# Row pitch of 288 columns for the scaled activations and their residues, and another column split of the gate-rank products

**Profiler page.** The page is one execution under the profiler, slowest core; times in us unless marked ns, Lnnn a source line. Parts: engine busy times, 40 slices in busy tenths (PEclk is TensorE's granted clock), DMA queues, the critical chain, the costliest instruction groups (busy, mean ns, idle before and its releaser), DMA issues.

```text
span 1601.2 us, 32321 instructions
## 1 busy us (share of the span) xinstructions
PE 1555.5 (97%) x12500; PEld 1507.2 (94%) x12500; DVE 1050.0 (66%) x1636; ACT 804.2 (50%) x1296; POOL 106.4 (7%) x137
## 2 busy tenths in 40 slices
PE   7999999999999999999999799999999999999998
PEld 5999999999998899999988579999999999999998
DVE  4578756666656567775558757666567786576654
ACT  4566545444453456564345546444355754454442
POOL 1000011000210000000220000000110000200000
PEclk9999999999998999999999899999999999999999
DMA  5444555555564348886667615555554445555553
GB/s 191 157 160 135 162 181 184 183 183 177 165 196 140 126 146 264 290 278 206 240 235 277 239 61 179 182 183 171 193 189 159 146 149 182 185 177 179 179 178 103
DMA packets 268085, 292.66 MB, mean 183 GB/s; under 512 B 6068, under 2 KB 260404, under 8 KB 267982
## 3 DMA queue, kind: packets, MB, share of 16 engines
q1 hardware_dynamic: 264860, 283.32, 53.5%
q0 software_dynamic: 2544, 7.83, 1.4%
q10 hardware_dynamic: 578, 0.08, 0.0%
HBM read 282.99 MB, written 8.22 MB: 182 GB/s over the span
## 4 chain that ended last, share of the span: by engine, by line
PE 89%; DVE 4%; ACT 3%; DMA 2%; issue 1%; SPq 0%; POOL 0%; DVEq 0%; POOLq 0%; ACTq 0%
PE banks L498 26%; PE banks L500 26%; PE banks L502 26%; ACT whi L464 2%; DVE wlo L472 1%; PE banks L965 1%; PE banks L2088 1%; PE banks L1449 1%; PE banks L956 1%; DMA raw<-in_w_in_c 1%; PE banks L519 1%; PE banks L2222 0%; DMA raw<-in_w_in_b 0%; PE banks L2259 0%; DMA raw<-in_w_in_a 0%
## 5 line engine op out<-in xcount | busy, mean ns | idle before, releaser
L464 ACT ACTIVATE whi<-raw 128x1024 fp32r<-128x1024 f32 (+1 forms) x480 | 500.7, 1044 | 628.3 <-PE banks L502 542.5
L472 DVE TENSOR_TENSOR wlo<-raw,whi 128x1024 fp32r<-128x1024 f32 (+1 forms) x480 | 580.7, 1211 | 340.6 <-ACT whi L464 340.2
L498 PE MATMUL banks<-xh,whi 128*128 128x264 f32 x2560 | 742.5, 290 | 5.2 <-DVE xl L620 4.4
L500 PE MATMUL banks<-xl,whi 128*128 128x264 f32 x2560 | 728.0, 284 | 0.0
L502 PE MATMUL banks<-xh,wlo 128*128 128x264 f32 x2560 | 727.4, 284 | 0.0
L498 PEld LDWEIGHTS banks<-xh,whi 128*128 128x128 f32 x2560 | 485.3, 190 | 9.3 <-DVE xl L620 5.3
L500 PEld LDWEIGHTS banks<-xl,whi 128*128 128x128 f32 x2560 | 485.6, 190 | 0.8 <-issue 0.5
L502 PEld LDWEIGHTS banks<-xh,wlo 128*128 128x128 f32 x2560 | 482.7, 189 | 0.0
L498 PE MATMUL banks<-acth,whi 128*128 128x264 f32 x1216 | 346.2, 285 | 1.5 <-DVE actl L1707 1.5
L500 PE MATMUL banks<-actl,whi 128*128 128x264 f32 x1216 | 345.4, 284 | 0.0
L502 PE MATMUL banks<-acth,wlo 128*128 128x264 f32 x1216 | 345.1, 284 | 0.0
(11 more groups left out here) (325 smaller groups left out, 1080.0 us busy)
## 6 DMA issues: line engine op xcount, KB each, us to landing
raw<-in_w_up SPq DMA_DIRECT2D x88, 1024.0 KB, 4.9
raw<-in_w_in_a SPq DMA_DIRECT2D x48, 1024.0 KB, 5.0
raw<-in_w_down SPq DMA_DIRECT2D x32, 1024.0 KB, 5.0
raw<-in_w_out_a SPq DMA_DIRECT2D x24, 1024.0 KB, 5.0
raw<-in_w_down SPq DMA_DIRECT2D x16, 768.0 KB, 4.3
raw<-in_w_in_b SPq DMA_DIRECT2D x12, 1024.0 KB, 5.1
raw<-in_w_in_c SPq DMA_DIRECT2D x12, 1024.0 KB, 5.2
states<-in_state_gla SPq DMA_DIRECT2D x8, 512.0 KB, 6.2
```

What stands on the lines that cost most here:

```text
L464: act.activation(whi[:, slot, 0:k, side], raw[:, slot, 0:k, side], ACT.Copy)\
L472: dve.tensor_tensor(wlo[:, slot, 0:k, side], raw[:, slot, 0:k, side], whi[:, slot, 0:k, side].bitcast(F32), ALU.subtract)\
L498: pe.matmul(bank[:, 0:TOK], whi[:, slot, c, side], rh[:, c0 + c, :], start=(c0 + c == 0), stop=False)
L500: pe.matmul(bank[:, 0:TOK], whi[:, slot, c, side], rl[:, c0 + c, :], start=False, stop=False)
```

**Timings so far.**

| what | value |
|---|---|
| time, median of 3 | 1595.71 us (1594.8 to 1595.91) |
| span of the profiled execution | 1601.2 us |
| instructions | 32321 |
| TensorE busy | 1555.5 us, 97% of the span, 12500 matmuls |
| VectorE busy | 1050.0 us, 66% |
| ScalarE busy | 804.2 us, 50% |
| GpSimd busy | 106.4 us, 7% |
| TensorE's share of the chain that ended last | 89% |
| granted TensorE clock, 300 to 400 us | 1.00 |

**Reference program.**

```python
def gla_mixer(h, s0, w_in, w_gate, b_gate, gn, w_out):
    ...
    q, k, v, g, gl = jnp.split(h @ w_in, [dq, 2 * dq, 2 * dq + dv, 2 * dq + 2 * dv], axis=-1)
    log_a = jax.nn.log_sigmoid((gl @ w_gate + b_gate).astype(jnp.float32)) / GLA_GATE_NORM
    ...
xp = xp + mp                                                    # every layer, and the same for xs
xp = xp + swiglu(rms_norm(xp, norm_ffn[i]), w_up[i], w_down[i])
```

**Patch.** The rows of `xh` and `xl` get a pitch of 288 columns (1152 bytes) in place of 264 (1056 bytes). All their other readers and writers still use 264 columns of each row. GpSimd clears the 24 columns behind each row of `xl` at the start. The gate-rank products of each chunk are reordered: the one with `xl` comes first and streams 288 columns, the one with `xh` 264, and that with `rank_lo` is cut in two, 256 and 8 columns. Tiles laid out behind `xl` move up by 1536 bytes.

```diff
+ROW = 288
...
-        xh = sb("xh", [P, DC, TOK], F32R)
-        xl = sb("xl", [P, DC, TOK], F32R)
+        xh = sb("xh", [P, DC, ROW], F32R)
+        xl = sb("xl", [P, DC, ROW], F32R)
...
-                pe.matmul(bank[:, 0:TOK], whi[:, slot, c, side], rh[:, c0 + c, :],
+                pe.matmul(bank[:, 0:TOK], whi[:, slot, c, side], rh[:, c0 + c, 0:TOK],
...
         def pool_setup(pool):
+            pool.memset(xl[:, :, TOK:ROW].bitcast(F32), 0.0).then_inc(pads_cleared, 1)
...
                     pe.wait_ge(gate_landed, 32)
                     w(pe, "rank")
+                    pe.wait_ge(pads_cleared, 1)
                     for c in range(DC):
-                        for k, (weight, moving) in enumerate(((rank_hi, xh), (rank_hi, xl), (rank_lo, xh))):
-                            mm = pe.matmul(ps[7][0:RANK, 0:TOK], weight[:, c, :], moving[:, c, :],
-                                           start=(c == 0 and k == 0), stop=(c == DC - 1 and k == 2))
+                        pe.matmul(ps[7][0:RANK, 0:ROW], rank_hi[:, c, :], xl[:, c, :], start=(c == 0),
+                                  stop=False, skip_group_check=True)
+                        pe.matmul(ps[7][0:RANK, 0:TOK], rank_hi[:, c, :], xh[:, c, 0:TOK], start=False,
+                                  stop=False, skip_group_check=True)
+                        pe.matmul(ps[7][0:RANK, 0:SEQ], rank_lo[:, c, :], xh[:, c, 0:SEQ], start=False,
+                                  stop=False, skip_group_check=True)
+                        mm = pe.matmul(ps[7][0:RANK, SEQ:TOK], rank_lo[:, c, :], xh[:, c, SEQ:TOK], start=False,
+                                       stop=(c == DC - 1), skip_group_check=True)
                     gla_t.did(mm, "gl")
```

More of the change, by code:

```diff
@@ L332, in build @@
         table_landed = sem("table_landed")
+        pads_cleared = sem("pads_cleared")
         ones_done = sem("ones_done")
@@ L497, in tile_mms @@
             for c in chunks:
-                pe.matmul(bank[:, 0:TOK], whi[:, slot, c, side], rh[:, c0 + c, :],
+                pe.matmul(bank[:, 0:TOK], whi[:, slot, c, side], rh[:, c0 + c, 0:TOK],
                           start=(c0 + c == 0), stop=False)
-                pe.matmul(bank[:, 0:TOK], whi[:, slot, c, side], rl[:, c0 + c, :],
+                pe.matmul(bank[:, 0:TOK], whi[:, slot, c, side], rl[:, c0 + c, 0:TOK],
                           start=False, stop=False)
-                mm = pe.matmul(bank[:, 0:TOK], wlo[:, slot, c, side], rh[:, c0 + c, :],
+                mm = pe.matmul(bank[:, 0:TOK], wlo[:, slot, c, side], rh[:, c0 + c, 0:TOK],
                                start=False, stop=(c0 + c == depth - 1))
@@ L619, in new_chunk_lo @@
             dve.wait_ge(xh_done, DC * norm + m + 1)
-            dve.scalar_tensor_tensor(out=xl[:, m, :], in0=x[:, m, :], scalar=cols[:, gain + m:gain + m + 1],
-                                     in1=xh[:, m, :].bitcast(F32), op0=ALU.mult, op1=ALU.subtract)\
+            dve.scalar_tensor_tensor(out=xl[:, m, 0:TOK], in0=x[:, m, :], scalar=cols[:, gain + m:gain + m + 1],
+                                     in1=xh[:, m, 0:TOK].bitcast(F32), op0=ALU.mult, op1=ALU.subtract)\
                 .then_inc(xl_done, 1)
@@ L626, in new_chunk_scalar @@
             act.wait_ge(bank_read, tile + 1)
-            act.activation(xh[:, m, :], x[:, m, :], ACT.Copy, scale=cols[:, gain + m:gain + m + 1])\
+            act.activation(xh[:, m, 0:TOK], x[:, m, :], ACT.Copy, scale=cols[:, gain + m:gain + m + 1])\
                 .then_inc(xh_done, 1)
```

**Effect.** New time over old: 1.0038, so close to no change.

The changed kernel takes 1601.28 us, median of 8 runs (1598.65 to 1606.13), against 1595.88 us for the kernel before in the same runs (1594.8 to 1597.53). The ratio is 1.0038, with a 95% interval of 1.0029 to 1.0047: slower by about 6 us (4.6 to 7.5); the two medians themselves lie 5.4 us apart.

What follows compares the result with a forecast made beforehand. The prediction took TensorE to bound the kernel. About +0.6 us from the gate-rank block and nothing from the pitch gave 1596.2 us, with a range of 1594.4 to 1598.2 us.

Steps and rivals of the forecast that it cites:

- The step that failed: In products reading `xh` or `xl`: row starts do not affect streaming, since chunk steps are all 0.36 to 0.37 us.
- the term for the pitch: In the 7680 products that read `xh` or `xl`: the wider pitch should move nothing.
- three steps from one chunk of features to the next: In TensorE's timeline before the change: chunks start at alternating alignments, yet each step of three products is 0.36 to 0.37 us.
- within 0.2%: For the whole kernel: the forecast outcome of a time within 0.2% of before, chance 0.86.
- TensorE bounds the kernel: Whole kernel: TensorE is busy 97% of the span and makes 89% of the chain that ended last.
- The gate-rank block: 24 products in 2.89 us on the chain: 192 more columns, 8 more products and loads add about 0.6 us.
- The price of one more short product with its load: In the gate-rank block: 8 columns cannot hide the next load, 30 to 94 ns each, 0.25 to 0.75 us together.
- Clearing the pads: On GpSimd, busy 7% of the span: one small instruction, more than 400 us before its first reader.
- The tiles that were moved: Tiles laid out behind `xl`: they keep their accesses; no size was given.
- The way to a slower kernel: In the 7680 products reading these rows: pitch adds a nanosecond each, 7.7 us, to 1603.5 us; slower by over 0.2%, chance 0.08.

**Why the prediction was wrong.**

The main cause: the new pitch makes every tile of 24 products that read the scaled activations or their residues take 2920 ns instead of 2900, because the rows lie differently against the weights that TensorE loads in the same time. There are 320 such tiles; in those that other work interrupts the loss is somewhat smaller, so they come to 5.6 us and not to 320 x 20 ns. With the pitch changed alone the kernel took 1.0029 times as long as before (1.0017 to 1.0041), against 1.0038 for the whole change, and the tiles took 2920 ns. With the new gate-rank products alone, at the old pitch, it was 1.0003 (0.9987 to 1.0019), with tiles of 2900 ns.

The step that failed: "the streaming rate does not depend on where a row starts, and the pitch should move nothing". It put the term for the pitch at nothing, where it came to 5.6 us (the mean step from product to product grew by 0.73 ns, over 7680 products). The prediction took this from three steps from one chunk of features to the next, all 0.36 to 0.37 us in a timeline of the kernel before. Two things were wrong with it.

- The reading was too coarse. The effect is 0.8 ns in a product of 121 ns, 2.5 ns in such a step, and the timeline prints 10 ns. Nor are the steps even: read to the nanosecond, those from chunk to chunk in the kernel before run from 356 to 371 ns. Over a whole tile the effect is 20 ns and repeats to the nanosecond; the count in 100 us shows it as 825 against 830. At 7680 products, 0.4 ns each is already 3 us, the bound of "within 0.2%", so a rate read to 10 ns could not carry a chance of 0.86.
- The old layout cannot show what another would cost. At 1056 bytes the chunks do start in different places, but a row's start does not set the price by itself. With both weight buffers moved by 64 bytes and the rows kept in place modulo 512 bytes a tile at the new pitch fell from 2920 to 2907 ns; with both moved it was 2920 again. Rows at the very same bytes took 2907 ns with the weights at their old place and 2920 ns with them 64 bytes further on.

The other points:

- That TensorE bounds the kernel there, so that each nanosecond of a product reaches the end, held: 5.6 us more of streaming and 0.25 us more of gate-rank products, 5.9 us, against 6 us measured (4.6 to 7.5). There is no sign that a wait absorbed any of it, though the interval leaves room for about 1 us.
- The gate-rank block was forecast at 0.3 to 0.8 us, 0.6 the likeliest, and grew by 0.25 us, from 2.89 to 3.14. The price of one more short product with its load was put at 30 to 94 ns, and 27 ns were measured from its start to the next, though the load of 16 columns lasts 94 ns: it was mostly hidden after all.
- Clearing the pads took 0.26 us on GpSimd, 0.8 us into the run and long before any reader, and no cost of it shows, as forecast. The tiles that were moved kept their pace: products that read `acth` stayed at 2900 ns.
- The way to a slower kernel that the prediction named was a nanosecond more in each of the 7680 products, 7.7 us, with a chance of 0.08. It came, with 0.73 ns and 5.6 us. The mechanism was on the page and dismissed by the argument above.
- Two sums are off by 0.1 us and change nothing: 1595.71 us with 0.6 and with 7.7 us more are 1596.3 and 1603.4 us, not 1596.2 and 1603.5.

The Trainium skill, "SBUF — State Buffer", section "Who interferes with whom", gives TensorE two independent read ports, one for the moving operand and one for weight loads, and says that only the port pair shared by VectorE and GpSimd causes contention. By that the pitch would be free, as predicted, and a tile would take the same time in any layout. The runs disagree: a tile took 2900 to 2947 ns by the places of the rows and the weights, and 2880 to 2887 ns with weights of 16 columns. The measurement decides.

What stays open is what meets inside the memory or TensorE. That the relative place matters is shown. That wide weight loads are needed is shown less well: with products of 16 weight columns the wide pitch lost nothing (2880 ns a tile against 2887 at the old pitch), but these also write to 16 partitions in place of 128, and the 7 ns between the layouts have no account. A clash of the two reads in one part of the memory is the reading that fits, and no run looked at it directly. Nor do the runs give a rule by which the time of a layout could be worked out ahead.

**What to carry to other kernels.**

Where TensorE streams without a pause, the pitch and first byte of an operand can be part of the time of each product: a padded row need not be free, even if no instruction reads the pad (here it cost 20 ns in 2900), and a change of layout has to be multiplied by the number of products that read it. Judge such a change by whole tiles of products at full clock or by the count in a long stretch, never by single steps or by one span against another. When a layout must change, try a few first bytes: here 64 bytes of offset changed the cost of the new pitch from 20 to 7 ns a tile.

**What the runs showed of the hardware that was not expected.**

- The tile times are all 2880 ns plus a whole number of steps of 6.67 ns, to the nanosecond: 2887 (1 step), 2900 (3), 2907 (4), 2920 (6), 2933 (8), 2947 (10). A step is 16 cycles of 2.4 GHz, and 2880 ns are 288 cycles for each of 24 products of 264 columns. What the 24 cycles beyond the columns are, even with weights of 16 columns, was not looked into.
- The time of a tile does not depend on which of the two weight buffers or halves of 512 bytes it uses: it is the same through a whole projection.
- A product of 8 columns between longer ones, with 16 columns of weights to load, takes 27 ns to the next start.
